# Low parts of the gated layers' weight blocks by an adding DMA instead of a GpSimd subtraction

## The chip, the core and the metric

The kernel runs on one core of one Trainium2 chip. The metric is the device time of one execution in microseconds. The times shown are of three runs. The profile is of one more execution, which has a time of its own.

## The reference

Two decoder layers over a prompt of 1024 tokens and 8 sample tokens, 1032 columns in all, model width 1024. Only the gated feed-forward (`conv_ffn`) that ends each of the two layers is touched by the change:

```python
def conv_ffn(h, buf, w_up, dw, dwb, w_down):        # w_up 1024 x 5632, w_down 2816 x 1024
    u = h @ w_up
    full = jnp.concatenate([buf.astype(u.dtype), u], axis=1)
    gt, val = jnp.split(causal_dwconv(full, dw) + dwb, 2, axis=-1)
    return (jax.nn.silu(gt) * val) @ w_down, full[:, -(FFN_CONV_W - 1):]
```

## The kernel before

All data is fp32. A product of two fp32 matrices is made of three fp32r products: high part of the weights by high and by low part of the data, and low part of the weights by the high part of the data. A high part is a copy that is cast to fp32r, a low part is what the raw value has beyond it.

In a gated layer the weights come in **blocks** of 128x512 numbers, 184 per layer (`NB`). A block has a high and a low half, and blocks lie in turn in three slots of SBUF (`block_of`: `Wh` first half, `Wl`, `Wh` second half; the last four of a layer have places of their own, `lb`). The order of the blocks is fixed by hand: `up(2i)` with 7 blocks, `down(i-1)` with 4, `up(2i+1)` with 7, for i from 1 to 9; then `up(20)`, `up(21)`, `down(9)`, `down(10)`. What is said of a block b by position is said as f, f+1 and so on from the first block of its `up` or `down`.

- `up(q)` makes the q-th 128 gate and the q-th 128 value rows out of seven products (a scheme that saves one of eight products by sums of blocks). Each `half_product` is 24 matmuls of 128x128 by 258 columns. Four of the seven blocks (f+2, f+3, f+5, f+6) are sums of raw blocks, which GpSimd makes in place (`sum_of`).
- `down(i)` takes two finished chunks of 128 rows back to the model width: eight outputs m of 24 matmuls. Outputs 0 to 3 need blocks f and f+1, outputs 4 to 7 need f+2 and f+3.
- For each block: SP loads the raw numbers into one of four units of `wraw`. ScalarE casts them into the high half (`high`, semaphore `b_hi`), after TensorE has released the slot, that is, has used the block three before (`b_used`). GpSimd subtracts the high half from the unit into the low half (`low`, semaphore `b_lo`, line 614). TensorE waits for `b_lo`, then runs the block's matmuls (line 1124 in `up`, line 1196 in `down`). GpSimd's sums are line 619. ScalarE's instructions all bear line 1325, VectorE's lines 1825, 1829 and 1833.
- Each engine works through its own queue in the order in which the code is written. On ScalarE the casts stand between evacuations (`copy_p1`, `copy_p5`), the first tap of the depthwise convolution (`first_tap`), the silu (`gate`) and the cast of the product (`product_hi`). `copy_p1` writes the buffer `ub` that the convolution of the chunk before still reads, so it waits for VectorE's last tap on the gate rows (`gate_last`). VectorE's taps (`tap`, line 1829) come in pairs: 1024 columns of the prompt, then 8 of the samples.

An `up` after an `up` (an **even** one: q = 4, 6, and so on, and the last, 21) has the convolution of the chunk before beside it. An **odd** `up` follows a `down`, which has that convolution beside it. The first, `up(2)`, is of the even kind.

Of the kernel before, what the change touches and what calls it, by code (L numbers as in the profile page):

```python
# [30 lines left out]
P = 128  # L31
# [105 lines left out]
UP_UNIT = (0, 3, 3, 3, 1, 2, 1)  # L137
# [3 lines left out]
def build(nc, x_in, mem_in, wts, memw, cons, rope, selc, par, stc, stf0, stf1, stret,  # L141
          cache_k, cache_v, cmk, cmv, ptab,
          y, o_sbk, o_sbv, o_retp, o_rets, o_cvp, o_cvs, o_ffn0, o_ffn1, o_st0, o_st1, o_mk, o_mv):
    with ExitStack() as ctx:
# [183 lines left out]
        def ss(name):  # L328
# [12 lines left out]
            "b_hi": NB, "b_lo": NB, "b_used": NB, "s_sum": 80, "up_copy": 2 * 20, "up_ev": 8 * 20, "f_x": 8 * SEC, "q_d": 6 * SEC,  # L341
# [53 lines left out]
        def _(sp):  # L395
# [112 lines left out]
            def ffn(l, t0):  # L508
# [60 lines left out]
                if l == 0:  # L569
                    sp.wait_ge(*of_layer(l, "b_lo", NB))  # L570
                    weights(T_W1, T_W1 + 2)
# [20 lines left out]
        def _(pool):  # L592
# [15 lines left out]
            def ffn(l):  # L608

                def low(b, u):  # L610

                    blk = block_of(b)
                    pool.wait_ge(*of_layer(l, "b_hi", b + 1))
                    pool.tensor_tensor(blk[:, HW:2 * HW], units[u], blk[:, 0:HW].bitcast(F32),  # L614
                                       ALU.subtract).then_inc(ss("b_lo"), 1)

                def sum_of(out, a, b, op):

                    pool.tensor_tensor(out, a, b, op).then_inc(ss("s_sum"), 1)  # L619

                def up(q):

                    n, f, landed = q - 2, up_block(q), 16 * up_job(q) + 16
                    u0, u1, u2, u3 = units
# [9 lines left out]
                    pool.wait_ge(*of_layer(l, "b_lo", f + 3))  # L634
# [4 lines left out]
                    pool.wait_ge(*of_layer(l, "b_lo", f + 5))  # L639
                    sum_of(u1, u1, u3, ALU.subtract)  # L640
                    low(f + 5, 2)
                    pool.wait_ge(*of_layer(l, "s_sum", 4 * n + 4))
                    low(f + 6, 1)

                def down(i):

                    for d, u in enumerate(DOWN_UNIT):
                        low(down_block(i) + d, u)
# [30 lines left out]
        def _(pe):  # L679
# [435 lines left out]
            def ffn(l, nk, t0, freed):  # L1115

                def half_product(b, s, xs, fresh):

                    blk = block_of(b)
                    pe.wait_ge(*of_layer(l, "b_lo", b + 1))  # L1120
                    for k in range(KH):
                        for a, (w, x) in enumerate(((0, 0), (0, 1), (HW, 0))):
                            for g in range(2):
                                ins = mm(ps[:, 2 * s + g, 0:NQ], blk[:, w + k * P:w + (k + 1) * P],  # L1124
                                         xs[x][:, k, g * NQ:(g + 1) * NQ], start=fresh and k == 0 and a == 0,
                                         stop=k == KH - 1 and a == 2, skip_group_check=True)
                    ins.then_inc(ss("b_used"), 1)
# [50 lines left out]
                def down(i, bank):  # L1178
# [3 lines left out]
                    for m in range(8):  # L1182
                        if m < 2:
                            bank("AC"[m])
                            bank("BD"[m])
                        else:
                            pe.wait_ge(*of_layer(l, "f_x", 8 * i + (m - 1)))
                        for kk in range(2):
                            b = f + 2 * (m // 4) + kk
                            if m % 4 == 0:  # L1190
                                pe.wait_ge(*of_layer(l, "b_lo", b + 1))
                            col = (m % 4) * P
                            G = rows_r[slot_of(2 * i + kk)]
                            for a, (w, x) in enumerate(((0, 0), (0, 1), (HW, 0))):
                                for g in range(4):
                                    ins = mm(ps[:, 4 * (m % 2) + g, 0:NQ], block_of(b)[:, w + col:w + col + P],  # L1196
                                             G[x][:, g * NQ:(g + 1) * NQ], start=kk == 0 and a == 0,
                                             stop=kk == 1 and a == 2)
                            if m % 4 == 3:
                                ins.then_inc(ss("b_used"), 1)  # L1200
                        if m % 4 != 3:
                            ins.then_inc(ss("q_d"), 1)
# [16 lines left out]
            def last_down():  # L1219
# [11 lines left out]
                for m in range(GRP * KC):  # L1231
                    g, n = m // KC, m % KC
                    if g == 0 and n % 4 == 0:
                        pe.wait_ge(*of_layer(1, "b_lo", NB_RING + 2 * (n // 4) + 2))
# [82 lines left out]
        def _(act):  # L1317
# [255 lines left out]
            def ffn(l, e1, nk, t0, freed):  # L1573
# [25 lines left out]
                def high(b):  # L1599
# [17 lines left out]
                    fn(block_of(b)[:, 0:HW], units[u], ACT.Copy, ss("b_hi"))  # L1617

# [49 lines left out]
                def up(q, c):  # L1668
# [154 lines left out]
        def _(dve):  # L1823
# [439 lines left out]
            def ffn(l, e1, nk, t0, freed):  # L2263
# [80 lines left out]
                def combine(q):  # L2344
# [33 lines left out]
                def up(q, c):  # L2378

                    if c is not None:  # L2380
# [4 lines left out]
                        gated_lo(c)  # L2385
                    combine(q)
# [414 lines left out]
```

## Time and profile before

| | |
|---|---|
| runs | 3368.82, 3369.04, 3370.23 us; median 3369.04 |
| profiled execution | 3365.26 us, span of its profile 3363.3 us |
| mean granted TensorE clock | 0.973 of full speed |
| TensorE busy | 3141.3 us (93%), 21134 matmuls |
| VectorE, ScalarE, GpSimd busy | 2164.8 us (64%), 1058.7 us (31%), 1145.4 us (34%) |
| DMA | 238.56 MB, mean 71 GB/s; none from GpSimd's queue |
| the gated layers | from about 1089 to 1821 us and from about 2621 us to the end |

The span is what the profiled instructions take; the execution's own time is 2 us longer. TensorE is busy nearly throughout, so what matters is each gap of TensorE, who ended it, and how slowly the matmuls run behind it. A row of the timeline gives start and length, and in square brackets the idle time of the engine just before and who ended it.

### The profile page before, as it was taken

The numbers are of one execution on the slowest core, as the hardware profiler recorded it, in microseconds if no ns is written. First come the engines' busy times: TensorE is split into PE (matmuls) and PEld (weight loads), VectorE is DVE, ScalarE is ACT, GpSimd is POOL, SyncE is SP. The second block draws the span as 40 slices with busy tenths as digits, with TensorE's granted clock in tenths as the row PEclk, the third lists the DMA queues.
The fourth block names the chain that finished last, engine by engine and source line by source line (L and its number), as shares of the span: only waits on it lengthen the run. The fifth ranks groups of instructions, "written<-read, shape, count | busy, mean of one in ns | idle before, by whom it ended". The sixth has DMA issues, their size and how long they took to land.

```text
span 3363.3 us, 51204 instructions
## 1 busy us (share of the span) xinstructions
PE 3141.3 (93%) x21134; PEld 2895.9 (86%) x21134; DVE 2164.8 (64%) x3099; ACT 1058.7 (31%) x1605; POOL 1145.4 (34%) x704
## 2 busy tenths in 40 slices
PE   7999997899999999999999999799999899999998
PEld 7888886799589899999999877599679899999997
DVE  5655677543337767657677999651436766766768
ACT  4775222310223333233334222410122333333333
POOL 2112111232023555556662000132013466556662
PEclk9999998899999999999999999899999999999999
DMA  3111445214301111111112010112601111111112
GB/s 134 45 51 44 158 145 188 94 72 191 154 26 43 42 52 45 42 52 42 55 42 60 32 38 13 39 69 112 246 19 50 34 44 55 48 42 49 45 46 76
DMA packets 109178, 238.56 MB, mean 71 GB/s; under 512 B 24042, under 2 KB 31850, under 8 KB 107122
## 3 DMA queue, kind: packets, MB, share of 16 engines
q1 hardware_dynamic: 98962, 222.19, 19.0%
q10 hardware_dynamic: 9984, 13.09, 1.1%
q8 instruction: 167, 2.74, 0.3%
q14 instruction: 65, 0.53, 0.1%
HBM read 218.65 MB, written 17.32 MB: 70 GB/s over the span
## 4 chain that ended last, share of the span: by engine, by line
PE 70%; DVE 20%; issue 5%; ACT 2%; DMA 2%; POOL 1%; SPq 0%; DVEq 0%; ACTq 0%; PEldq 0%; POOLq 0%; PEld 0%
PE ps L686 25%; PE ps L1124 17%; PE ps L1196 14%; DVE row L1829 4%; DVE ca L1829 4%; DVE ub L1825 2%; PE ps L1081 2%; PE ps L1002 2%; PE ps L990 2%; PE ps L1058 2%; PE ps L819 1%; PE ps L789 1%; DVE row L1825 1%; DVE t L1825 1%; DVE junk L2031 1%
## 5 line engine op out<-in xcount | busy, mean ns | idle before, releaser
L601 POOL CAST Wh<-wraw 128x1024 fp32r<-128x1024 f32 x86 | 91.9, 1068 | 1537.7 <-PE ps L686 1161.8
L614 POOL TENSOR_TENSOR Wh<-wraw,Wh 128x512 fp32r<-128x512 f32 x240 | 364.3, 1523 | 425.8 <-ACT Wh L1325 425.8
L686 PE MATMUL ps<-Hh,Wh 128*128 128x344 f32 x1632 | 368.4, 334 | 42.4 <-DVE Hl L1825 17.6
L1825 DVE TENSOR_TENSOR X<-ps,X 128x1032 f32<-128x1032 f32 (+1 forms) x216 | 247.6, 1147 | 229.0 <-PE ps L686 157.9
L686 PE MATMUL ps<-Hl,Wh 128*128 128x344 f32 x1632 | 349.9, 323 | 0.0
L686 PE MATMUL ps<-Hh,Wl 128*128 128x344 f32 x1632 | 347.8, 322 | 0.0
L686 PEld LDWEIGHTS ps<-Hh,Wh 128*128 128x128 f32 x1632 | 277.7, 191 | 70.4 <-issue 32.7
L1124 PE MATMUL ps<-Hh,Wh 128*128 128x258 f32 x1888 | 323.1, 285 | 12.2 <-POOL Wh L614 12.1
L1124 PE MATMUL ps<-Th,Wh 128*128 128x258 f32 x1280 | 235.8, 299 | 63.3 <-POOL Wh L614 60.3
L1325 ACT ACTIVATE Wh<-wraw 128x512 fp32r<-128x512 f32 (+1 forms) x254 | 163.4, 651 | 410.3 <-PE ps L1124 151.5
L1825 DVE TENSOR_TENSOR ub<-ps,ub 128x516 f32<-128x516 f32 x160 | 110.3, 689 | 281.9 <-PE ps L1124 281.9
L1124 PEld LDWEIGHTS ps<-Hh,Wh 128*128 128x128 f32 x1888 | 267.8, 190 | 16.4 <-issue 16.4
L686 PEld LDWEIGHTS ps<-Hl,Wh 128*128 128x128 f32 x1632 | 279.6, 191 | 0.0
L686 PEld LDWEIGHTS ps<-Hh,Wl 128*128 128x128 f32 x1632 | 275.6, 190 | 0.0
L619 POOL TENSOR_TENSOR wraw<-wraw 128x512 f32<-128x512 f32 x160 | 269.1, 1682 | 17.7
L1196 PE MATMUL ps<-rowr,Wh 128*128 128x258 f32 x2016 | 266.1, 283 | 0.0
L1124 PEld LDWEIGHTS ps<-Th,Wh 128*128 128x128 f32 x1280 | 195.7, 204 | 68.8 <-issue 57.2
L1196 PEld LDWEIGHTS ps<-rowr,Wh 128*128 128x128 f32 x2016 | 252.8, 190 | 0.5 <-DVE X L1825 0.4
L1196 PE MATMUL ps<-rowr,Wl 128*128 128x258 f32 x1824 | 248.8, 285 | 0.1
L1829 DVE SCALAR_TENSOR_TENSOR row<-ub,prm,row 128x1024 f32<-128x1024 f32 x176 | 245.1, 1392 | 2.5 <-ACT row L1325 2.5
L614 POOL TENSOR_TENSOR Wl<-wraw,Wl 128x512 fp32r<-128x512 f32 x120 | 178.7, 1489 | 177.7 <-ACT Wl L1325 177.7
L603 POOL TENSOR_TENSOR Wl<-wraw,Wh 128x1024 fp32r<-128x1024 f32 x86 | 235.1, 2734 | 6.9
(300 smaller groups left out, 6181.3 us busy)
## 6 DMA issues: line engine op xcount, KB each, us to landing
wraw<-in_wts SPq DMA_DIRECT2D x248, 256.0 KB, 2.6
wraw<-in_wts SPq DMA_DIRECT2D x100, 512.0 KB, 3.5
cc<-in_cmk SPq DMA_DIRECT2D x16, 1024.0 KB, 10.1
cc<-in_cmv SPq DMA_DIRECT2D x16, 1024.0 KB, 10.7
pg<-in_ck SPq DMA_DIRECT2D x48, 256.0 KB, 2.8
pg<-in_cv SPq DMA_DIRECT2D x48, 256.0 KB, 2.8
mwa<-in_memw SPq DMA_DIRECT2D x16, 512.0 KB, 8.4
mwb<-in_memw SPq DMA_DIRECT2D x16, 512.0 KB, 8.5
```

Of the source, the lines that this page charges most:

```text
L601: pool.tensor_copy(Wh[:, j, :], wraw[:, j, :]).then_inc(w_hi, 1)
L603: pool.tensor_tensor(Wl[:, j, :], wraw[:, j, :], Wh[:, j, :].bitcast(F32), ALU.subtract).then_inc(w_split, 1)
L614: pool.tensor_tensor(blk[:, HW:2 * HW], units[u], blk[:, 0:HW].bitcast(F32), ALU.subtract).then_inc(ss("b_lo"), 1)
L619: pool.tensor_tensor(out, a, b, op).then_inc(ss("s_sum"), 1)
L686: ins = mm(o, w[:, wcol[0], wcol[1]:wcol[1] + P], r, start=first and a == 0, stop=last and a == 2)
L990: ins = mm(ps[:, mk_bank(c), 0:MEM], mws[c % 4][:, k * P:(k + 1) * P], nmem["memT"][:, k, :], start=k == 0, stop=k == KC - 1)
L1002: ins = mm(ps[:, 6 - 2 * half + m, :], nmem["memT"][:, 2 * kk + k, m * P:(m + 1) * P], mws[t % 4][:, k * 512:(k + 1) * 512], start=(kk == ...
L1124: ins = mm(ps[:, 2 * s + g, 0:NQ], blk[:, w + k * P:w + (k + 1) * P], xs[x][:, k, g * NQ:(g + 1) * NQ], start=fresh and k == 0 and a == 0, ...
L1196: ins = mm(ps[:, 4 * (m % 2) + g, 0:NQ], block_of(b)[:, w + col:w + col + P], G[x][:, g * NQ:(g + 1) * NQ], start=kk == 0 and a == 0, stop ...
L1325: ins = act.activation(out, in_, f, **kw)
L1825: ins = dve.tensor_tensor(out, a, b, op)
L1829: ins = dve.scalar_tensor_tensor(out=out, in0=in0, scalar=scalar, in1=in1, op0=op0, op1=op1)
```

## The change

The low half of a gated block is made by two other steps. ScalarE writes the block a second time, negated, into the low half (the output's cast to fp32r makes it minus the high part). Then a DMA from GpSimd's queue adds the raw numbers to it: for blocks that are raw weights straight from HBM, for the four sums of an `up` from the unit that holds the sum. TensorE's waits are split: the high half alone starts a block, its low half is waited for behind the matmuls that use the high half, which now all come first. Units are released when the negated part is written, or, where the adding DMA reads them, when that has landed. Three things move: in an even `up` ScalarE casts block f+3 before the silu (`gate`) and not behind it; a sum of GpSimd goes to another unit (`u0`); VectorE's low part of the product (`gated_lo`) goes behind the first step of `combine`. The semaphore `b_lo` becomes three, and two semaphores of another stage are merged, which moves nothing there.

```diff
-UP_UNIT = (0, 3, 3, 3, 1, 2, 1)
+UP_UNIT = (0, 3, 3, 0, 1, 2, 1)
@@ SP: reload of the units
 def after_up(u, q):
     n, f = q - 2, up_block(q)
+    sp.wait_ge(*low_done(l, f + {0: 3, 3: 2, 2: 5, 1: 6}[u]))
     if u in (0, 3):
-        sp.wait_ge(*of_layer(l, "s_sum", 4 * n + (3 if u == 0 else 4)))
-    else:
-        sp.wait_ge(*of_layer(l, "b_lo", f + (6 if u == 2 else 7)))
+        sp.wait_ge(*of_layer(l, "s_sum", 4 * n + (4 if u == 0 else 3)))
 def after_down(u, i):
-    sp.wait_ge(*of_layer(l, "b_lo", down_block(i) + DOWN_UNIT.index(u) + 1))
+    sp.wait_ge(*negated(l, down_block(i) + DOWN_UNIT.index(u)))
@@ GpSimd
-def low(b, u):
-    blk = block_of(b)
-    pool.wait_ge(*of_layer(l, "b_hi", b + 1))
-    pool.tensor_tensor(blk[:, HW:2 * HW], units[u], blk[:, 0:HW].bitcast(F32), ALU.subtract).then_inc(ss("b_lo"), 1)
+def low(b, src):
...
+    pool.wait_ge(*negated(l, b))
+    pool.dma_start(block_of(b)[:, HW:2 * HW], src, accum_op=ALU.add).then_inc(low_done(l, b)[0], 16)
 def up(q):
-    low(f, 0)
-    low(f + 1, 3)
+    low(f, raw(val, 0))
+    low(f + 1, raw(gate, 1))
     sum_of(u3, u2, u3, ALU.add)
     sum_of(u2, u0, u2, ALU.subtract)
-    low(f + 2, 3)
-    sum_of(u3, u3, u0, ALU.subtract)
-    low(f + 3, 3)
-    low(f + 4, 1)
-    sum_of(u1, u1, u3, ALU.subtract)
-    low(f + 5, 2)
-    low(f + 6, 1)
+    low(f + 2, u3)
+    sum_of(u0, u3, u0, ALU.subtract)
+    low(f + 3, u0)
+    low(f + 4, raw(val, 1))
+    sum_of(u1, u1, u0, ALU.subtract)
+    low(f + 5, u2)
+    low(f + 6, u1)
@@ TensorE, half_product (down alike: both blocks' high halves, then both low halves)
-pe.wait_ge(*of_layer(l, "b_lo", b + 1))
-for k in range(KH):
-    for a, (w, x) in enumerate(((0, 0), (0, 1), (HW, 0))):
...
+pe.wait_ge(*high_done(l, b))
...
+pe.wait_ge(*low_done(l, b))
@@ ScalarE, high and up
 fn(block_of(b)[:, 0:HW], units[u], ACT.Copy, ss("b_hi"))
+fn(block_of(b)[:, HW:2 * HW], units[u], ACT.Copy, ss("b_hi"), scale=-1.0)
...
 copy_p1(q)
+high(f + 3)
 if c is not None:
     gate(c)
-high(f + 3)
 high(f + 4)
```

How the change moves instructions is shown at three places. In these lists `Wh` and `Wl` stand for whole slots, high and low half alike.

TensorE in a `down`, outputs m=3 and m=4, before (`rowr_158` and `rowr_159` are high and low part of the first chunk, `rowr_160` and `rowr_161` of the second):

```order
L1196 MATMUL ps<-rowr_158,Wl 128x258 x4
L1196 MATMUL ps<-rowr_159,Wl 128x258 x4
L1196 MATMUL ps<-rowr_158,Wl 128x258 x4
L1196 MATMUL ps<-rowr_160,Wh 128x258 x4
L1196 MATMUL ps<-rowr_161,Wh 128x258 x4
L1196 MATMUL ps<-rowr_160,Wh 128x258 x4
L1196 MATMUL ps<-rowr_158,Wh 128x258 x4
L1196 MATMUL ps<-rowr_159,Wh 128x258 x4
L1196 MATMUL ps<-rowr_158,Wh 128x258 x4
L1196 MATMUL ps<-rowr_160,Wl 128x258 x4
L1196 MATMUL ps<-rowr_161,Wl 128x258 x4
L1196 MATMUL ps<-rowr_160,Wl 128x258 x4
```

The same place in the change:

```order
L1218 MATMUL ps<-rowr_158,Wl 128x258 x4
L1218 MATMUL ps<-rowr_159,Wl 128x258 x4
L1218 MATMUL ps<-rowr_160,Wh 128x258 x4
L1218 MATMUL ps<-rowr_161,Wh 128x258 x4
L1218 MATMUL ps<-rowr_158,Wl 128x258 x4
L1218 MATMUL ps<-rowr_160,Wh 128x258 x4
L1218 MATMUL ps<-rowr_158,Wh 128x258 x4
L1218 MATMUL ps<-rowr_159,Wh 128x258 x4
L1218 MATMUL ps<-rowr_160,Wl 128x258 x4
L1218 MATMUL ps<-rowr_161,Wl 128x258 x4
L1218 MATMUL ps<-rowr_158,Wh 128x258 x4
L1218 MATMUL ps<-rowr_160,Wl 128x258 x4
```

The first six rows are m=3, the last six m=4. The low half of the first block (`rowr_158` the second time) is now used last but one, so its slot is released 4 matmuls ahead of the end of m=3 and no more 12; the fourth block is in that slot. Its low half (last row) is now wanted 20 matmuls into m=4, where the whole block was wanted 12 matmuls in.

GpSimd in an odd `up` and the `down` behind it, before:

```order
L619 TENSOR_TENSOR wraw<-wraw 128x512 x2
L614 TENSOR_TENSOR Wh<-wraw,Wh 128x512
L619 TENSOR_TENSOR wraw<-wraw 128x512
L614 TENSOR_TENSOR Wh<-wraw,Wh 128x512
L614 TENSOR_TENSOR Wl<-wraw,Wl 128x512
```

and now:

```order
L636 TENSOR_TENSOR wraw<-wraw 128x512 x2
L632 DMA Wh<-wraw 128x512
L636 TENSOR_TENSOR wraw<-wraw 128x512
L632 DMA Wh<-wraw 128x512
L632 DMA Wl<-in_wts 128x512
```

The places are the same: each subtraction has become the issue of an adding DMA, and the sums still stand between them.

ScalarE in an even `up`, from `copy_p1` (`ub<-ps`) to `copy_p5`, before:

```order
L1325 ACTIVATE ub<-ps 128x516
L1325 ACTIVATE row_150<-row_150 128x1032
L1325 ACTIVATE Wh<-wraw 128x512
L1325 ACTIVATE Wl<-wraw 128x512
L1325 ACTIVATE Wh<-wraw 128x512
L1325 ACTIVATE ub<-ps 128x516
```

and now:

```order
L1348 ACTIVATE ub<-ps 128x516
L1348 ACTIVATE Wh<-wraw 128x512 x2
L1348 ACTIVATE row_150<-row_150 128x1032
L1348 ACTIVATE Wl<-wraw 128x512 x2
L1348 ACTIVATE Wh<-wraw 128x512 x2
L1348 ACTIVATE ub<-ps 128x516
```

Every cast is now a pair, and block f+3 (the first `Wh` pair) comes ahead of the silu, but still behind `copy_p1`.

## Rows read from the trace of the kernel before

**Rows 1.** Page, costliest groups: TensorE in `up`; busy, mean ns | idle before, releaser.
```profile
L1124 PE MATMUL ps<-Th,Wh 128*128 128x258 f32 x1280 | 235.8, 299 | 63.3 <-POOL Wh L614 60.3
```

**Rows 2.** Timeline, PE: first and last of the long waits; start, length, [idle before].
```profile
1108.19 0.80 PE L1124 MATMUL ps<-Th,Wh 128*128 128x258 f32 x2 [3.22 <-POOL Wh L614]
...
3283.64 0.48 PE L1124 MATMUL ps<-Th,Wl 128*128 128x258 f32 x2 [2.97 <-POOL Wl L614]
```

**Rows 3.** Timeline, PE, 1400 to 1480 us: a down, an odd and an even up.
```profile
1412.66 3.05 PE L1196 MATMUL ps<-rowr,Wh 128*128 128x258 f32 x24
1415.59 1.73 PE L1196 MATMUL ps<-rowr,Wl 128*128 128x258 f32 x12
...
1425.82 0.40 PE L1124 MATMUL ps<-Hh,Wh 128*128 128x258 f32 x2
...
1431.61 0.40 PE L1124 MATMUL ps<-Hh,Wl 128*128 128x258 f32 x2
...
1452.32 0.48 PE L1124 MATMUL ps<-Hh,Wh 128*128 128x258 f32 x2 [0.28 <-POOL Wh L614]
...
1458.43 0.48 PE L1124 MATMUL ps<-Th,Wh 128*128 128x258 f32 x2 [2.97 <-POOL Wh L614]
...
1459.05 1.06 PE L1124 MATMUL ps<-Th,Wh 128*128 128x258 f32 x4
```

**Rows 4.** Timeline, ScalarE, the same stretch (ACTq: its DMA issue).
```profile
1412.91 0.63 ACT L1325 ACTIVATE Wl<-wraw 128x512 fp32r<-128x512 f32 x1 [2.31 <-PE ps L1196]
...
1428.10 0.63 ACT L1325 ACTIVATE Wl<-wraw 128x512 fp32r<-128x512 f32 x1 [2.84 <-POOL wraw L619]
...
1454.68 0.60 ACT L1325 ACTIVATE ub<-ps 128x516 f32<-128x516 f32 x1 [4.56 <-DVE ftl L1833]
...
1456.13 0.62 ACT L1325 ACTIVATE Wh<-wraw 128x512 fp32r<-128x512 f32 x1
1456.65 0.62 ACT L1325 ACTIVATE Wl<-wraw 128x512 fp32r<-128x512 f32 x1
...
1460.72 0.34 ACTq L1655 DMA_DIRECT2D out_ffn<-ftl  x1
```

**Rows 5.** Timeline, GpSimd, the same stretch.
```profile
1413.62 1.91 POOL L614 TENSOR_TENSOR Wl<-wraw,Wl 128x512 fp32r<-128x512 f32 x1 [6.62 <-ACT Wl L1325]
...
1425.34 1.29 POOL L614 TENSOR_TENSOR Wh<-wraw,Wh 128x512 fp32r<-128x512 f32 x1 [8.54 <-ACT Wh L1325]
1426.78 2.73 POOL L619 TENSOR_TENSOR wraw<-wraw 128x512 f32<-128x512 f32 x2
...
1430.82 1.28 POOL L619 TENSOR_TENSOR wraw<-wraw 128x512 f32<-128x512 f32 x1
...
1449.89 2.28 POOL L614 TENSOR_TENSOR Wh<-wraw,Wh 128x512 fp32r<-128x512 f32 x1
1452.25 2.29 POOL L619 TENSOR_TENSOR wraw<-wraw 128x512 f32<-128x512 f32 x1
...
1456.89 1.40 POOL L614 TENSOR_TENSOR Wh<-wraw,Wh 128x512 fp32r<-128x512 f32 x1 [2.35 <-ACT Wh L1325]
```

**Rows 6.** Timeline, VectorE, the same stretch: taps of the even up.
```profile
1448.70 2.32 DVE L1829 SCALAR_TENSOR_TENSOR row<-ub,prm,row 128x1024 f32<-128x1024 f32 x1
1450.95 1.25 DVE L1829 SCALAR_TENSOR_TENSOR row<-stf,prm,row 128x8 f32<-128x8 f32 x1
1452.12 1.27 DVE L1829 SCALAR_TENSOR_TENSOR row<-ub,prm,row 128x1024 f32<-128x1024 f32 x1
...
1454.48 0.16 DVE L1833 COPY ftl<-ub 128x10 f32<-128x10 f32 x1
...
1455.75 0.22 DVE L1829 SCALAR_TENSOR_TENSOR row<-stf,prm,row 128x8 f32<-128x8 f32 x1
```

**Rows 7.** DMA issues: line engine op, count, KB each, median us to landing.
```profile
wraw<-in_wts SPq DMA_DIRECT2D x248, 256.0 KB, 2.6
wraw<-in_wts SPq DMA_DIRECT2D x100, 512.0 KB, 3.5
```

More of the change, by code:

```diff
@@ L271, in build, with low_done, high_done, negated @@
         units = [wraw[:, u // 2, (u % 2) * HW:(u % 2 + 1) * HW] for u in range(4)]
+        def low_done(l, b):
+            return of_layer(l, f"b_lo{b % 3}", 16 * (b // 3 + 1))
+        def high_done(l, b):
+            return of_layer(l, "b_hi", 2 * b + 1)
+        def negated(l, b):
+            return of_layer(l, "b_hi", 2 * b + 2)
         def block_of(b):
@@ L569, in ffn @@
                 if l == 0:
-                    sp.wait_ge(*of_layer(l, "b_lo", NB))
+                    sp.wait_ge(*negated(l, NB - 1))
                     weights(T_W1, T_W1 + 2)
@@ L1119, in half_product @@
                     blk = block_of(b)
-                    pe.wait_ge(*of_layer(l, "b_lo", b + 1))
+                    pe.wait_ge(*high_done(l, b))
                     for k in range(KH):
-                        for a, (w, x) in enumerate(((0, 0), (0, 1), (HW, 0))):
+                        for x in range(2):
                             for g in range(2):
-                                ins = mm(ps[:, 2 * s + g, 0:NQ], blk[:, w + k * P:w + (k + 1) * P],
-                                         xs[x][:, k, g * NQ:(g + 1) * NQ], start=fresh and k == 0 and a == 0,
-                                         stop=k == KH - 1 and a == 2, skip_group_check=True)
+                                mm(ps[:, 2 * s + g, 0:NQ], blk[:, k * P:(k + 1) * P], xs[x][:, k, g * NQ:(g + 1) * NQ],
+                                   start=fresh and k == 0 and x == 0, stop=False, skip_group_check=True)
+                    pe.wait_ge(*low_done(l, b))
+                    for k in range(KH):
+                        for g in range(2):
+                            ins = mm(ps[:, 2 * s + g, 0:NQ], blk[:, HW + k * P:HW + (k + 1) * P],
+                                     xs[0][:, k, g * NQ:(g + 1) * NQ], start=False, stop=k == KH - 1,
+                                     skip_group_check=True)
                     ins.then_inc(ss("b_used"), 1)
@@ L1187, in down @@
                             pe.wait_ge(*of_layer(l, "f_x", 8 * i + (m - 1)))
[L1188 to L1200, printed above, removed]
+                        col = (m % 4) * P
+                        for w in range(2):
+                            for kk in range(2):
+                                b = f + 2 * (m // 4) + kk
+                                if m % 4 == 0:
+                                    pe.wait_ge(*(low_done if w else high_done)(l, b))
+                                G = rows_r[slot_of(2 * i + kk)]
+                                for x in range(2 - w):
+                                    for g in range(4):
+                                        ins = mm(ps[:, 4 * (m % 2) + g, 0:NQ], block_of(b)[:, w * HW + col:w * HW + col + P],
+                                                 G[x][:, g * NQ:(g + 1) * NQ], start=w == 0 and kk == 0 and x == 0,
+                                                 stop=w == 1 and kk == 1)
+                                if m % 4 == 3 and w:
+                                    ins.then_inc(ss("b_used"), 1)
                         if m % 4 != 3:
@@ L1233, in last_down @@
                     if g == 0 and n % 4 == 0:
-                        pe.wait_ge(*of_layer(1, "b_lo", NB_RING + 2 * (n // 4) + 2))
+                        for kk in range(2):
+                            pe.wait_ge(*low_done(1, NB_RING + 2 * (n // 4) + kk))
                     if m == 4:
@@ L2350, in combine @@
                     dve.wait_ge(*of_layer(l, "b_used", f + 4))
+                    dve.wait_ge(*of_layer(l, "f_conv", conv_at(q - 1, "val_last")))
                     tt_(v1, part(3), g0, ALU.add, ss("up_ev"))
+                    if between is not None:
+                        gated_lo(between)
                     dve.wait_ge(*of_layer(l, "b_used", f + 5))
@@ L2384, in up @@
                         gated(c)
-                        gated_lo(c)
-                    combine(q)
+                    combine(q, c)
                 def down(i, c):
```

33 lines of the change are left out of this document (18 added, 15 removed).

## The prediction

> **What bounds the kernel now.** The page comes first. TensorE is busy 93% of the span, so only its gaps in the gated layers can be won, and anything that opens new gaps there costs. The costliest group of `up` [rows 1] shows who ends them: 60.3 us of idle time were ended by GpSimd's subtraction. The timeline of TensorE alone, read through both layers, says that this is one wait that recurs: about 3 us in front of block f+3 of every even `up` and of `up(2)` and `up(21)`, 11 per layer, 22 in all, from the first to the last of [rows 2]. In front of f+2 there are 0.28 us more [rows 3]. So some 22 x 3.25 = 71 us are there to be won. Behind a wait a group of four matmuls can take 1.06 us [rows 3], twice its usual time; I leave what the lower clock costs out of the sum and let it widen the range.
>
> Why f+3 is late is read from the other engines' timelines of the same `up`. ScalarE sat idle until VectorE's copy to `ftl` and ran `copy_p1` at 1454.68; behind it come the silu and, at 1456.13, the cast of f+3 [rows 4]. GpSimd subtracted at 1456.89, and TensorE went on at 1458.43 [rows 5, 3]. VectorE was late because it and GpSimd hold each other up: taps of 1024 columns take 1.27 us or 2.32 us, taps of 8 columns 0.22 or 1.25 us [rows 6], and the subtraction beside them 2.28 us instead of 1.29 [rows 5].
>
> A block of `up` lasts 24 matmuls: two blocks lie 5.79 us apart [rows 3], so 2.89 us each and 0.1206 us a matmul. This pace sets all deadlines below.
>
> **What a low part costs now and then.** Before: a subtraction of about 1.3 us, then TensorE may start. After: a second pass on ScalarE (two casts in a row start 0.52 us apart and last 0.62 us [rows 4]), GpSimd's issue, and a transfer. The trace shows neither an adding DMA nor any DMA of GpSimd's, so I need two prices. **A**, from the negated part to the landed sum: a plain load of the same 256 KB from SP lands after 2.6 us [rows 7], which is the lower bound, since the adding transfer moves no less. It also reads its target, twice the bytes; a 512 KB load takes 3.5 us [rows 7]. **I**, what the issue keeps of GpSimd's queue: at least 0.34 us as on ScalarE's queue [rows 4], at most the 1.29 us of the subtraction that it replaces [rows 5], as it moves no data through GpSimd. I take the middle, I = 0.8, and A = 3.5 + (0.8 - 0.34) = 4.0 us. Upper bound of A: 3.5 + 0.9 for one more pass over 256 KB (the difference of the two loads) + 1.3 for the issue = 5.7.
>
> The Trainium skill's page "DMA: Bandwidth & Descriptors" (Anatomy of one DMA — SWDGE (gpsimd) path) gives a DMA from GpSimd's queue 2.0 us plus its bytes at 436 GB/s, without an add; for 256 KB that makes an estimate of 2.6 us. By it the sum below would come out as in the fast rival; no row of GpSimd's queue is here to test it.
>
> **The sum, place by place.** T is when a part of the program ends on TensorE.
>
> *Middle of a `down`* (20 of them). Output m=3 ends at T = 1412.66 + 12 x 0.1206 = 1414.1 [rows 3]; the merged row holds 12 matmuls of m=3 and 12 of m=4. Before, the slot was released at 1412.66, the cast began 0.25 us later, the subtraction at 1413.62 ended at 1415.5, and TensorE took the block at 1415.59 [rows 4, 5, 3]: just in time, at most 0.1 us lost. In the change the slot is released 4 matmuls ahead of T, at T - 0.48. Cast from T - 0.23, negated part done 0.52 + 0.62 later at T + 0.91, transfer from T + 1.0, landed T + 1.0 + A = T + 5.0. Wanted 20 matmuls into m=4, at T + 2.4. A new wait of 2.6 us, 2.5 more than before. 20 x 2.5 = **+50 us**. The last `down` of each layer begins with a block in the same position: 2.6 us, and 4.4 where layer 2's end wants both low halves at once: **+7**.
>
> *Odd `up`* (18). Block f+1 gets its slot as above and GpSimd issues its transfer at T + 1.0, where the subtraction began at 1425.34, before T = 1425.82 [rows 5, 3]. The two sums behind it (2.73 us [rows 5]) end at T + 1.0 + 0.8 + 2.73 = T + 4.53. The cast pair of f+2 fits beside the second (it began when the first sum ended, 1428.10 [rows 4]). Landed T + 4.55 + 4.0 = T + 8.55; wanted T + 2 x 2.89 + 16 x 0.1206 = T + 7.71: wait 0.84. Then issue 0.8, third sum 1.28 [rows 5], cast pair 1.24: f+3 leaves at T + 7.9, lands T + 11.9, wanted T + 11.4: 0.5. 18 x 1.3 = **+24 us**.
>
> *Even `up`* (22 with the first and the last). With the subtractions gone only two or three sums still stand beside VectorE's first taps. Of the three clashes (about 1.05, 1.03 and 1.03 us, long form minus short [rows 6]) I give back 1.3 us, so `copy_p1` starts at 1453.4. The cast of f+3 starts 0.5 later and ends at 1454.5; TensorE wants it 2.89 us after f+2, at 1452.04 + 2.89 = 1454.9, so the wait in front of the block is gone. But the negated part ends at 1455.04, the low half lands at 1459.1, and is wanted 16 matmuls into the block, at 1456.86: a wait of 2.25 us in its middle, against 3.25. 22 x (-1.0) = **-22 us**.
>
> *At nothing:* ScalarE's 368 extra passes (368 x 0.52 = 191 us) lie in its idle time, 31% busy, except where the chains above count them; without that cover each would delay TensorE by its 0.52 us. The second read of raw weights (208 of 368 blocks, 55 MB) runs beside a DMA load far from its top. SP gets some units later, as it now waits for transfers, but a unit is wanted again several blocks on, a slack above the 2.6 us of a load. The start of each layer makes its first blocks one after the other as before.
>
> Sum: 50 + 7 + 24 - 22 = +59 us. The profiled execution took 3365.3 us, 3.8 below the median of the runs, so 3424 against its own time, and **3428 us** against the median.
>
> **The rivals.**
>
> *The transfer is quick, and the change wins.* With A = 2.6 the `down` costs 20 x (1.2 - 0.1) = 22 us, the odd `up` nothing, the ends 2, and the even `up` waits 0.85 us in place of 3.25: 22 x -2.4 = -53. Sum -29: 3340 us; with clock regained, less. For it: a plain load does land after 2.6 us. Against: the add reads its target too, and software issues it. The sum changes its sign at about A = 3.1, where the middle of the `down` loses 20 x 1.6 = 32, the odd `up` 8, and the even `up` gains 22 x 1.9 = 42.
>
> *The issue is held up or dear.* GpSimd's issue might collide with VectorE as its subtractions did, by some 1 us [rows 5]: I = 1.8, A = 5.0. Then the `down` loses 20 x 3.5 = 70, the odd `up` 2.8 + 1.4 us, 18 x 4.2 = 76, the ends 9, and the even `up` gains nothing: +155, 3524 us. For it: the collisions in rows 5 and 6. Against: those are instructions that read data through GpSimd, and an issue reads none. By the Trainium skill's page "SBUF — State Buffer" (Who interferes with whom) VectorE shuts out descriptor writing only in its two-port modes, which it does not run with two inputs from SBUF; the rows here show no issue to test that on.
>
> *The gains and losses cancel*, A near 3.1: within 7 us of the median.
>
> **How the numbers follow.** The likeliest case (A from 3.3 to 4.6, own range 3382 to 3470) has 0.42, the dear one 0.21, the quick one 0.30, the tie 0.07. A measurement of this kernel can tell 0.2%, 7 us. So faster 0.30, same 0.07, slower 0.63. Low end: the quick rival less 8 us of clock, 3332. High end: the dear rival, 3524; beyond it lies A = 5.7 with I = 1.29, some +180 us.
>
> **What would show it.** Right: waits of 2 to 3 us on TensorE in front of a low half (one matmul group into a block) in the middle of every `down`, about 1 us in odd `up`s, 2 us in even ones; the DMA issues showing 3.5 to 4.5 us to landing; 8-column taps at 0.22 us more often. Wrong: landings under 3 us and `down`s without a gap (quick rival); GpSimd's issues over 1.5 us and gaps in f+1 and f+2 of odd `up`s (dear rival); gaps in front of high halves, which would mean that ScalarE has become the bound.

## The result and the profile after

The changed kernel takes **3559.4 us** (median of four runs, 3554.7 to 3566.0), the kernel before beside it 3368.9: a ratio of **1.057** (95% interval 1.055 to 1.059), 190 us slower. Forecast were 3428 us and a range from 3332 to 3524. The direction was right, the size was not.

The page of the changed kernel: busy time by engine, the queue of GpSimd's DMAs (packets, MB, share of 16 engines), the chain that ended last, and two rows of the DMA issues (count, KB each, median us to landing).

```profile
span 3560.9 us, 51501 instructions
PE 3210.9 (90%) x21134; PEld 2946.1 (83%) x21134; DVE 2050.1 (58%) x3099; ACT 1241.9 (35%) x1973; POOL 874.3 (25%) x704
q0 software_dynamic: 52992, 96.49, 16.2%
PE 54%; DVE 15%; DMA 14%; issue 6%; ACT 5%; POOL 4%; SPq 0%; ACTq 0%; DVEq 0%; PEldq 0%; PEld 0%; POOLq 0%
wraw<-in_wts SPq DMA_DIRECT2D x248, 256.0 KB, 4.7
Wh<-in_wts POOLq DMA_DIRECT2D x120, 256.0 KB, 4.8
```

Two things can be read here at once. DMA is 14% of the chain that ended last; before, it had 2% (and GpSimd 1%). And SP's own loads of 256 KB, which the change does not touch, went from 2.6 us [rows 7] to 4.7. TensorE ran the same 21134 matmuls, in 3210.9 us of busy time instead of 3141.3: +69.6 us. The span grew by 197.6 us (from 3363.3), so 128.0 us are new idle time.

Where the idle time lies is told by the groups of TensorE, with the idle time before them and its releasers at the end of each row. The kernel after; L1218 is `down`, L1140 the high and L1145 the low halves of `up`:

```profile
L1218 PE MATMUL ps<-rowr,Wh 128*128 128x258 f32 x2016 | 319.4, 302 | 51.2 <-DMA Wh<-in_wts 51.2
L1218 PE MATMUL ps<-rowr,Wl 128*128 128x258 f32 x1824 | 297.2, 303 | 60.5 <-DMA Wl<-in_wts 60.4
L1145 PE MATMUL ps<-Hh,Wh 128*128 128x258 f32 x944 | 135.9, 286 | 19.4 <-DMA Wh<-in_wts 16.1 <-DMA Wh<-wraw 3.2
L1145 PE MATMUL ps<-Th,Wh 128*128 128x258 f32 x640 | 98.8, 298 | 53.5 <-DMA Wh<-wraw 48.6 <-DMA Wh<-in_wts 4.1
L1145 PE MATMUL ps<-Th,Wl 128*128 128x258 f32 x320 | 49.1, 298 | 9.4 <-DMA Wl<-wraw 9.4
```

The same view of the kernel before, for `down`:

```profile
L1196 PE MATMUL ps<-rowr,Wh 128*128 128x258 f32 x2016 | 266.1, 283 | 0.0
L1196 PE MATMUL ps<-rowr,Wl 128*128 128x258 f32 x1824 | 248.8, 285 | 0.1
```

The `down`s, which had no idle time, now have 111.7 us, all of it ended by the adding DMAs, and a matmul in them takes 302 ns instead of 283. The `up`s barely move: the wait of [rows 1] is gone, its successor stands in L1145, and over all groups of `up` idle time goes from 89.6 to 99.5 us. So the 197.6 us are 112 in the `down`s, 10 in the `up`s, 6 elsewhere, and 70 of longer busy time.

One `down` of the changed kernel on TensorE (start, length, [idle before]):

```profile
1511.35 0.74 PE L1218 MATMUL ps<-rowr,Wl 128*128 128x258 f32 x4 [0.33 <-DMA Wl<-in_wts]
1515.31 1.23 PE L1218 MATMUL ps<-rowr,Wh 128*128 128x258 f32 x4 [3.22 <-DMA Wh<-in_wts]
1516.34 1.92 PE L1218 MATMUL ps<-rowr,Wl 128*128 128x258 f32 x8
...
1520.28 1.14 PE L1218 MATMUL ps<-rowr,Wl 128*128 128x258 f32 x8
...
1531.72 0.75 PE L1218 MATMUL ps<-rowr,Wl 128*128 128x258 f32 x4 [3.03 <-DMA Wl<-in_wts]
```

There are two long waits in it, not one: at the start (1515.31) and in the middle (1531.72). Eight matmuls behind the first wait take 1.92 us, eight later ones 1.14. What GpSimd issued for these blocks, in its timeline:

```profile
1506.20 0.87 POOL L632 DMA_DIRECT2D Wl<-in_wts  x1 [4.16 <-ACT Wl L1348]
1507.73 0.87 POOL L632 DMA_DIRECT2D Wh<-in_wts  x1 [0.67 <-ACT Wh L1348]
...
1527.32 0.86 POOL L632 DMA_DIRECT2D Wl<-in_wts  x1 [14.23 <-ACT Wl L1348]
```

and SP's queue beside it:

```profile
1506.85 1.51 SPq L409 DMA_DIRECT2D wraw<-in_wts  x3
...
1527.05 0.33 SPq L409 DMA_DIRECT2D wraw<-in_wts  x1
```

The transfer issued at 1507.73 is there at 1515.31, 7.6 us later, and three loads of SP began around its issue. The one of 1527.32 is there at 1531.72, 4.4 us later, and a load of SP began 0.27 us ahead of it. The view of that source line has 368 issues; shown are the first of its groups (duration ns min/median/max) and its last line, which is over all of them:

```profile
L632 POOL DMA_DIRECT2D Wh<-in_wts x120: 862/867/1224, 1083.0 to 3495.2; - x120
...
DMA to landing us min/median/max: 3.3/4.7/7.8
```

Windows over the two gated layers (us, busy time of each engine with instructions, granted clock, DMA share, GB/s), before and after:

```profile
1086.00:1790.00 704.00, 660.36 (x5239) 652.72 (x5240) 484.03 (x504) 228.20 (x314) 403.70 (x261) 0.97 0.14 47
2590.00:3330.00 740.00, 694.05 (x5518) 685.81 (x5518) 522.90 (x554) 247.08 (x338) 415.75 (x267) 0.98 0.14 46
```

```profile
1083.00:1885.00 802.00, 696.08 (x5262) 676.89 (x5261) 427.12 (x502) 318.04 (x494) 270.80 (x261) 0.94 0.50 101
2660.00:3525.00 865.00, 756.59 (x5653) 735.82 (x5652) 480.23 (x561) 345.84 (x530) 284.45 (x270) 0.95 0.47 97
```

The DMA engines were busy 14% of the stretch and are now busy 47 to 50%, while GB/s only doubled; the granted clock fell from 0.97 and 0.98 to 0.94 and 0.95.

### The profile page after: what moved, and what is told of

It reads as the page before. It is cut to its first block, busy times and chain, and to the rows that moved or that the text cites. A ratio compares the mean times of both kernels' runs of the same rounds, so it can differ in the third digit from the quotient of the medians.

```text
span 3560.9 us, 51501 instructions
## 1 busy us (share of the span) xinstructions
PE 3210.9 (90%) x21134; PEld 2946.1 (83%) x21134; DVE 2050.1 (58%) x3099; ACT 1241.9 (35%) x1973; POOL 874.3 (25%) x704
## 3 DMA queue, kind: packets, MB, share of 16 engines
q0 software_dynamic: 52992, 96.49, 16.2%
## 4 chain that ended last, share of the span: by engine, by line
PE 54%; DVE 15%; DMA 14%; issue 6%; ACT 5%; POOL 4%; SPq 0%; ACTq 0%; DVEq 0%; PEldq 0%; PEld 0%; POOLq 0%
PE ps L702 26%; PE ps L1218 11%; DMA Wh<-in_wts 4%; DMA Wh<-wraw 4%; DVE ca L1853 3%; DMA Wl<-wraw 3%; DVE row L1853 3%; POOL wraw L636 2%; PE ps L1145 2%; DMA Wl<-in_wts 2%; DVE ub L1849 2%; ACT Wh L1348 2%; PE ps L1140 2%; PE ps L1097 2%; PE ps L1018 2%
## 5 line engine op out<-in xcount | busy, mean ns | idle before, releaser
L1348 ACT ACTIVATE Wh<-wraw 128x512 fp32r<-128x512 f32 (+1 forms) x494 | 287.9, 633 | 500.8 <-PE ps L1218 232.7
L1218 PE MATMUL ps<-rowr,Wh 128*128 128x258 f32 x2016 | 319.4, 302 | 51.2 <-DMA Wh<-in_wts 51.2
L1218 PE MATMUL ps<-rowr,Wl 128*128 128x258 f32 x1824 | 297.2, 303 | 60.5 <-DMA Wl<-in_wts 60.4
L702 PEld LDWEIGHTS ps<-Hh,Wh 128*128 128x128 f32 x1632 | 278.6, 192 | 69.9 <-issue 33.2
L1218 PEld LDWEIGHTS ps<-rowr,Wh 128*128 128x128 f32 x2016 | 289.9, 208 | 56.1 <-DMA Wh<-in_wts 56.0
L1218 PEld LDWEIGHTS ps<-rowr,Wl 128*128 128x128 f32 x1824 | 265.7, 208 | 66.5 <-DMA Wl<-in_wts 66.3
L632 POOL DMA_DIRECT2D Wh<-in_wts x120 | 105.1, 876 | 494.5 <-ACT Wh L1348 478.4
L1348 ACT ACTIVATE Wl<-wraw 128x512 fp32r<-128x512 f32 x240 | 138.0, 623 | 245.6 <-PE ps L1218 99.6
L1140 PE MATMUL ps<-Hh,Wh 128*128 128x258 f32 x944 | 192.0, 285 | 3.2 <-ACT Wh L1348 3.2
L1140 PE MATMUL ps<-Hl,Wh 128*128 128x258 f32 x944 | 191.4, 284 | 0.0
L702 PE MATMUL ps<-Hh_s,Wh 128*128 128x344 f32 x768 | 164.8, 323 | 0.0
```

The lines of the kernel that those rows point to most:

```text
L632: pool.dma_start(block_of(b)[:, HW:2 * HW], src, accum_op=ALU.add).then_inc(low_done(l, b)[0], 16)
L702: ins = mm(o, w[:, wcol[0], wcol[1]:wcol[1] + P], r, start=first and a == 0, stop=last and a == 2)
L1140: mm(ps[:, 2 * s + g, 0:NQ], blk[:, k * P:(k + 1) * P], xs[x][:, k, g * NQ:(g + 1) * NQ], start=fresh and k == 0 and x == 0, stop=False, s ...
L1218: ins = mm(ps[:, 4 * (m % 2) + g, 0:NQ], block_of(b)[:, w * HW + col:w * HW + col + P], G[x][:, g * NQ:(g + 1) * NQ], start=w == 0 and kk ...
L1348: ins = act.activation(out, in_, f, **kw)
```

## The experiments

The main theory was a chain: slot released, ScalarE's two passes, issue, landing, each with the length seen in the trace. Rivals were the second ScalarE pass, SP's later unit reloads, traffic that collides, and the addition itself. The kernel before, run beside them, took 3370.0 (e1 to e4), 3372.2 (e5 to e8) and 3370.3 us (e9, e10). Where idle time is given by place, it is summed over TensorE's timeline, layer 0 / layer 1. Differences between runs of different groups are good to a few us, as these three medians show.

### e1_order: the moved work alone

Kernel before, with the three moves that came along with the change, and GpSimd still subtracting:

```diff
-pe.wait_ge(*of_layer(l, "b_lo", b + 1))
-for a, (w, x) in enumerate(((0, 0), (0, 1), (HW, 0))):
+pe.wait_ge(*high_done(l, b))
+for x in range(2):
...
+pe.wait_ge(*low_done(l, b))
...
+high(f + 3)
 if c is not None:
     gate(c)
-high(f + 3)
...
-        gated_lo(c)
-    combine(q)
+    combine(q, c)
```

(the first part is `half_product`'s, and `down` likewise; then ScalarE's order; then VectorE's: `combine` now calls `gated_lo` behind its first step)

> The kernel before with only the moved work: matmuls with the high half first, split waits, the cast of f+3 ahead of the silu, the product's low part behind the first step of combine; low parts still by GpSimd's subtraction, no second pass on ScalarE, no adding DMA. Chain theory (the loss comes from the length of the way from a released slot to a landed low half): without the long way the moved work pays. The wait of 3.25 us in front of f+3 shrinks to about 0.3 us in 22 places, the middle of the downs stays without a wait (low half ready 1.8 to 2.4 us into m=4, wanted at 2.4): 3290 to 3320 us. Traffic theory (the loss comes from the adding DMAs slowing all DMAs): the same. If the moved work itself costs (the slot released 1 us later in a down), the downs show gaps and the time is 3369 or more.

Measured: **3298.2 us**, 0.978 of before (0.976 to 0.980). The group of [rows 1] now reads

```profile
L1132 PE MATMUL ps<-Th,Wh 128*128 128x258 f32 x640 | 130.9, 286 | 20.0 <-ACT Wh L1339 20.0
```

and each even `up` waits 1.0 us in front of f+3 in place of 3 (0.3 were expected; the time is as expected). The moves belong to the change but not to its transport; they are worth 72 us, and the transport costs all the more: 261 us against this kernel.

### e8_add: the second ScalarE pass without the DMA

e1 with the negated pass on all 184 blocks; GpSimd adds in place of the DMA:

```diff
-    pool.tensor_tensor(blk[:, HW:2 * HW], units[u], blk[:, 0:HW].bitcast(F32), ALU.subtract)
+    pool.tensor_tensor(blk[:, HW:2 * HW], units[u], blk[:, HW:2 * HW].bitcast(F32), ALU.add)
```

> All of the change but its transport: the moved work, and the second, negated ScalarE pass on all 184 blocks; but GpSimd adds raw and negated part by a tensor_tensor in place of the adding DMA, so no DMA is added and no memory read twice. Compare with 3298 of the moved work alone. Transport theory (the loss is the time from issue to landing of the adding DMA, 3.3 to 7.8 us, and what it collides with): the second pass costs its 0.5 us only where the low half is the late one, 20 to 60 places: 3300 to 3330. Rival (the second ScalarE pass on the chain is a large part of the loss): 3380 to 3450.

Measured: **3299.7 us** (0.978; 0.976 to 0.979), the same as e1. TensorE in `down`, and the window over layer 0:

```profile
L1210 PE MATMUL ps<-rowr,Wh 128*128 128x258 f32 x2016 | 291.1, 283 | 0.6 <-DVE X L1840 0.6
L1210 PE MATMUL ps<-rowr,Wl 128*128 128x258 f32 x1824 | 273.9, 286 | 6.3 <-DVE X L1840 6.3
```

```profile
1086.00:1780.00 694.00, 667.48 (x5432) 659.61 (x5433) 506.57 (x517) 329.17 (x506) 418.15 (x268) 1.00 0.16 49
```

The extra ScalarE passes cost nothing here, where no transfer hangs on them; in the change the order of the two passes is worth 58 us (e2). Everything that separates 3299.7 from 3559.4 comes with the DMA: issue, landing, source, the units and releases that it needs, and what it does to other transfers.

### e9_plain: the same DMAs without the addition

```diff
-    pool.dma_start(block_of(b)[:, HW:2 * HW], src, accum_op=ALU.add)
+    pool.dma_start(block_of(b)[:, HW:2 * HW], src)
```

> The changed kernel with its 368 added DMAs as plain copies: the addition is left out, so the low halves hold the raw weights and the output is not the reference's; queue, bytes, waits and sources are unchanged. In the changed kernel a 2048-byte packet of the adding DMA takes 178 ns, one of a plain load 84 ns, and a DMA lands 4.7 us (median) after its issue. Adding theory (the addition in the DMA engine is what makes landing late and crowds SP's loads): landing falls to 2.6 to 3.3 us, SP's 256-KB loads from 4.7 back to about 3, gaps in the middle of a down from 3.1 to 1.0 to 1.7 us, its start to 0.3 to 0.6, time 3340 to 3400. Queue theory (GpSimd's queue and its descriptors make it late, or a second stream of 256 KB at the same time, added to or not): landing 4.2 to 4.7 us, time 3500 to 3560.

Measured: **3385.8 us**, 1.005 of before (1.003 to 1.007). The page, the view of the issuing line and TensorE in `down`:

```profile
q0 software_dynamic: 52992, 96.49, 9.7%
wraw<-in_wts SPq DMA_DIRECT2D x248, 256.0 KB, 3.6
Wh<-wraw POOLq DMA_DIRECT2D x120, 256.0 KB, 2.6
```

```profile
L632 POOL DMA_DIRECT2D Wh<-in_wts x120: 530/530/699, 1087.4 to 3324.8; - x120
...
DMA to landing us min/median/max: 2.3/3.3/6.0
```

```profile
L1218 PE MATMUL ps<-rowr,Wh 128*128 128x258 f32 x2016 | 301.2, 290 | 21.2 <-DMA Wh<-in_wts 21.2
L1218 PE MATMUL ps<-rowr,Wl 128*128 128x258 f32 x1824 | 281.5, 292 | 38.8 <-DMA Wl<-in_wts 38.8
```

The addition alone is **174 us of the 260**. With the same packets and bytes the queue took 9.7% of the engines' time in place of 16.2%: a packet 99 ns (0.097 x 16 x 3387.0 us / 52992) against 174 ns with the addition. The issue takes 0.53 instead of 0.87 us, landing 3.3 instead of 4.7, and SP's loads come back to 3.6. Time and landing are as the adding theory had them; the `down`s wait more than it had (middles 2.0 us each, starts 1.1), and SP's loads stay above 3. The rest, 86 us above e8, is what 368 copies of 256 KB cost on this path without any addition, with the units and releases that go with them: 53 us of it is idle time in the `down`s (60.0 against 6.9) and 28 is TensorE's longer busy time; the `up`s have none of it (45.0 against 44.3).

### e5_release: SP reloads a unit only when the low half has landed

```diff
 def after_down(u, i):
-    sp.wait_ge(*negated(l, down_block(i) + DOWN_UNIT.index(u)))
+    sp.wait_ge(*low_done(l, down_block(i) + DOWN_UNIT.index(u)))
```

(likewise at the end of layer 0)

> The changed kernel, its adding DMAs still reading device memory a second time; only SP waits longer: the reload of a unit behind a down section waits until the low half of its block has landed, as in the kernel whose downs read the SBUF units, and not only until ScalarE's negated pass is done. Collision theory (SP's reloads, let go by the negated pass at the same moment as GpSimd issues its adding DMA, share the DMA engines with it): the downs behave as with SBUF units, gaps in the middle of a down about 2.1 us, at its start 0.3 to 0.6, time 3475 to 3495. Source theory (it is the second read of device memory that makes the adding DMA slow): gaps of 3.1 us in the middle stay, time 3545 to 3560. Against the longer wait itself: units that come later could delay the ups' first high pass, gaps at the start of even ups would then grow above the 0.3 us of now.

Measured: **3508.7 us**, 1.039 (1.036 to 1.041): between the two theories, 51 us of gain. Its four runs spread from 3497 to 3522, so the gain is good to some 10 us.

```profile
wraw<-in_wts SPq DMA_DIRECT2D x248, 256.0 KB, 3.9
L1219 PE MATMUL ps<-rowr,Wh 128*128 128x258 f32 x2016 | 310.2, 296 | 24.5 <-DMA Wh<-in_wts 24.4
L1219 PE MATMUL ps<-rowr,Wl 128*128 128x258 f32 x1824 | 290.8, 298 | 53.2 <-DMA Wl<-in_wts 53.1
```

At the starts of the `down`s idle time fell from 26.4 / 23.7 to 10.4 / 11.9 us, in the middles only from 30.6 / 31.0 to 28.3 / 27.0. A *longer* wait on SP makes the kernel faster: the reload that the negated part lets go runs into the adding transfers. SP's loads take 3.9 us instead of 4.7, although the DMA engines are as busy as in the change (0.52 and 0.50 of windows over the two layers, against 0.50 and 0.47): it is the moment that counts, not the mean load. The `up`s lose 8 us (107.7 against 99.5).

### e3_units: the downs' adding DMAs read the SBUF units

With the release of e5, and in `down`:

```diff
-    low(down_block(i) + d, raw(at + d // 2, d % 2))
+    low(down_block(i) + d, units[DOWN_UNIT[d]])
```

> The changed kernel with the downs' adding DMAs reading the units in SBUF and not HBM a second time; a unit is then reloaded only when its low part has landed. HBM reads fall by 88 x 256 KB = 23 MB. Traffic theory: landings and loads of the downs get shorter by 0.5 us and more, 3520 to 3540 us. Chain theory: the way from released slot to landed half is as long as before, and units come free later: 3555 to 3590 us, the gaps in the middle of the downs stay at 3.0 us.

Measured: **3474.4 us**, 1.030 (1.028 to 1.032).

```profile
L1218 PE MATMUL ps<-rowr,Wh 128*128 128x258 f32 x2016 | 302.6, 291 | 13.9 <-DMA Wh<-wraw 13.7
L1218 PE MATMUL ps<-rowr,Wl 128*128 128x258 f32 x1824 | 281.6, 292 | 37.6 <-DMA Wl<-wraw 37.6
```

The starts lose 6.3 / 3.4 us and the middles 21.0 / 20.5. Against e5, which has the same waits on SP, only the source differs: reading the weights a second time from device memory costs 34 us in the `down`s, give or take the spread of e5. Of the 85 us between this kernel and the change, the release has 51, taken in this order; the other source without the later release was not run.

### e4_order: another order of the units in down

```diff
-DOWN_UNIT = (0, 3, 2, 1)
+DOWN_UNIT = (3, 0, 2, 1)
+UP_LOAD = (0, 3, 2, 1)
```

> The changed kernel with the downs' first two blocks in swapped units (3 and 0 in place of 0 and 3), so that the load for the first block no longer waits for the landing of the up's f+3 but for that of f+2, some 4 us earlier. Unit theory (the starts of the downs, about 25 us of gaps per layer, are late because units are reloaded only after landings): gaps there fall to some 10 us per layer, 3525 to 3540 us. Chain or traffic theory alone: the second block's slot is what is late, the starts stay at 25 us per layer and the time within 10 us of 3559.

Measured: 3547.1 us, 1.052 (1.049 to 1.055), 12 us under the change, at the edge of the noise; the starts of the `down`s lost 25.3 / 24.0 us, as in the change. The theory that block f of the `down` waits for a unit which is loaded last fell. With e5, where units come later still and the time falls, the late unit is not what costs, although ScalarE does stand waiting for one.

### e2_swap: the negated pass first

```diff
-    fn(block_of(b)[:, 0:HW], units[u], ACT.Copy, ss("b_hi"))
     fn(block_of(b)[:, HW:2 * HW], units[u], ACT.Copy, ss("b_hi"), scale=-1.0)
+    fn(block_of(b)[:, 0:HW], units[u], ACT.Copy, ss("b_hi"))
```

> The changed kernel with ScalarE's two passes swapped: the negated one first, then the high one. The transfer may start 0.52 us sooner in each block, nothing else moves on the DMA engines. Chain theory: each of the roughly 90 waits for a landing whose block has its slot late (middle of the downs, f+3 of even ups, starts of downs) shrinks by about 0.5 us: 3500 to 3525 us, the gap in the middle of a down from 3.0 to 2.5 us. Traffic theory: landings end when the engines get to them, not when they start; 3550 to 3560 us.

Measured: 3501.6 us, 1.038 (1.037 to 1.040). The time is as expected, the place is not: the `up`s gained (their idle time fell from 99.5 to 75.3 us) and TensorE's busy time fell by 33 us, while the middles of the `down`s kept 29.1 / 29.8 us although their DMAs could leave 0.5 us earlier. The trace says how: f+3 of a `down` landed 4.8 us after its issue, in the change 4.3 (medians of 18 `down`s), so the transfer that left earlier arrived no sooner, as the traffic theory has it. One load of SP's was under way beside each; the order was not tried without it.

### e6_split, e7_cast, e10_split_cast: which move gives e1 its 72 us

Kernel before with parts of e1's edit: e6 has TensorE's part alone, e7 ScalarE's alone, e10 both. ScalarE's is

```diff
 copy_p1(q)
+high(f + 3)
 if c is not None:
     gate(c)
-high(f + 3)
```

and TensorE's, in `half_product` (`down` likewise),

```diff
-pe.wait_ge(*of_layer(l, "b_lo", b + 1))
+pe.wait_ge(*high_done(l, b))
...
+pe.wait_ge(*low_done(l, b))
```

> The kernel before with one of the three moves alone: TensorE multiplies all high halves first and waits for the low half apart; ScalarE's and VectorE's order as before, low halves by GpSimd's subtraction. Theory 1 (the 3.3 us gap before block f+3 of the even ups is a chain of silu, high pass, subtraction; each move takes a piece off it): the split takes off one subtraction, 1.3 of the 3.0 to 3.3 us on 20 places of some 3.0, and the second gap, and leaves most: 3320 to 3345. Rival (the split does all of what the three moves together gained): 3298 to 3305. Rival (the split alone gains nothing, the high half is what is late): 3360 to 3372.

> The kernel before with one move alone: ScalarE makes the high half of block f+3 ahead of the silu pass. The silu pass takes 1.27 us in the timeline and stands before the cast that TensorE's 3 us gap ends on. Theory 1 (chain): the gap in the 20 even ups shrinks by about 1 us to 2.0, and 20 x 1.0 to 1.3 makes 3342 to 3350. Rival (the cast waits for its unit, not for ScalarE): no gain, 3365 to 3372. Rival (this move is the whole gain of the three): 3298 to 3310.

> The kernel before with two of the three moves: TensorE's high halves first with the wait for the low half apart, and ScalarE's high pass of block f+3 ahead of the silu pass; VectorE's order as before. Alone the split gave 28 us (3344) and the cast nothing (3371); all three gave 3298. Theory (the chain that a split leaves ends on the high half, so that the cast's move starts to count only behind the split): 20 gaps of 2.0 us fall to 0.7, 3298 to 3315, and VectorE's move is worth under 15 us. Rival (VectorE's move is the missing part): 3335 to 3345.

Measured: e6 **3344.1** us (0.991; 0.989 to 0.993), e7 **3371.0** (0.999; 0.998 to 1.001), e10 **3346.9** (0.993; 0.990 to 0.995). The split gave what was expected, the cast nothing, alone or behind the split: two of three expectations fell. (The silu pass of that timeline took 1.06 us; 1.27 is a tap of VectorE's.) TensorE in e10, the group and one of eleven such waits per layer:

```profile
L1132 PE MATMUL ps<-Th,Wh 128*128 128x258 f32 x640 | 136.6, 296 | 70.7 <-DVE ub L1839 50.7 <-ACT Wh L1339 20.0
```

```profile
1459.43 0.50 PE L1132 MATMUL ps<-Th,Wh 128*128 128x258 f32 x2 [2.30 <-DVE ub L1839]
```

The wait for the cast did fall, to the 20.0 us of e1, but a wait for VectorE took its place: TensorE reaches block f+5 earlier and stands there 2.3 us, 50.7 us in all, until the first step of `combine`, which `gated_lo` holds up. The third move takes that away: 3346.9 to 3298.2, 49 us. So the split alone shows 28 us of the 72 and the cast alone none; VectorE's move alone was not run.

## Why the prediction was wrong

**In the `up`s the sum held, the places only in part.** Odd `up`s were to wait 24 us in sum, and wait 13.4 / 11.3. But f+2 was to have 15 of it and has 5.4, f+3 was to have 9 and has 9.6, and the other 10 us stand at f+1 and f+5, where no wait was forecast: that the sum met is partly luck. Even `up`s and the two single ones of each layer (`up(2)` and `up(21)`) were to gain 22 us and gained 15.5 (idle time 89.6 before, 74.1 after). In front of the low half of f+3 they were to wait 2.25 us each and wait 1.5, since the transfer landed after 3.3 us there (below) and not after 4.0; what this saved, and more, went to waits at other blocks. VectorE was to get time back, and did: the groups of its taps after the change, whose means were 1392 and 809 ns before (the short one is the 0.22 or 1.25 us of [rows 6]),

```profile
L1853 DVE SCALAR_TENSOR_TENSOR row<-ub,prm,row 128x1024 f32<-128x1024 f32 x176 | 226.5, 1287 | 2.5 <-ACT row L1348 2.5
...
L1853 DVE SCALAR_TENSOR_TENSOR row<-stf,prm,row 128x8 f32<-128x8 f32 x176 | 73.4, 417 | 0.0
```

All in all the `up`s were forecast at +2 us and lost 10.

**The middle of the `down`** was forecast at 2.6 us in each of 20 and is 30.6 + 31.0 = 61.6 us, 3.1 each: the term of 50 was 12 short. The wait was right in kind and A a little low: the transfer that counts there, f+3's, landed after 4.3 us (median of 18) and not 4.0. Over all 368 the median is 4.7, and the bounds of 2.6 and 5.7 do not hold the 7.8 us at the top. I was well met: 0.87 against 0.8.

**"A slack above the 2.6 us of a load" failed**, the first large miss. SP's later units and the second read were costed at nothing, as work beside "a DMA load far from its top". That load was the 14% of before. With 368 transfers whose packets take 174 ns it is half of the engines' time, SP's load lands after 4.7 us, and the adding DMA beside it after up to 7.8. At the starts of the `down`s this is 50 us that had no term. In e5 these 50 us fall to 22, in e3 to 10. The landings by place, read from the traces issue by issue, show the same (median us from issue to landing; in brackets how many of SP's loads were under way meanwhile in most of the 18 or 20 cases):

| block | change | e5 | e3 | e9 (no addition) |
|---|---|---|---|---|
| f+3 of even `up`s and `up(21)`, from SBUF | 3.3 [0] | 3.3 [0] | 3.3 [0] | 2.3 [0] |
| f+3 of `down(0)` to `down(8)`: the middle | 4.3 [1] | 4.0 [0] | 3.3 [0] | 3.2 [1] |
| f+1 of the same `down`s: the start | 6.2 [4 or 5] | 4.9 [2 or 3] | 4.0 [2 or 3] | 4.7 [4] |

The transfers of the `down`s read SBUF in e3 and device memory in the other three. With no load of SP's under way the addition costs 1.0 us (first row) and the source 0.7 (e5 against e3 in the second); at the start of a `down` the later reload alone takes 1.3 us off the landing. In time, 51 us return when the reload stays away from the landing, 34 more when the second read does. The prediction priced each transfer by itself and never asked what it does to the others.

**The clock left out of the sum** was the second large miss: +69.6 us of TensorE's busy time for the same matmuls. [Rows 3] showed the sign, four matmuls in 1.06 us behind a wait, and the prediction let it widen the range only; yet the range has 8 us for it, at the low end, and nothing at the high end, which is the *dear* rival alone. TensorE waits, and behind the wait it runs at the lower of its two levels, 1.2 in place of 2.4 GHz, as at 1516.34. In the gated layers the granted clock is 1.00 in e8, 0.97 and 0.98 before, 0.94 and 0.95 in the change: it goes with the idle time in these kernels. By the clock's records 286 us of the span ran at the lower level, 186 before and 137 in e8. TensorE was busy in 232 of the 286 and in 138 of the 186: 94 us more at half speed are worth 47 of the 70; the other 23 are not taken apart. No run changed the clock alone, so its share is worked out, not shown.

So, forecast against measured: `down`s and the ends of the layers 57 and 118 (12 in the middles, 50 at the starts), `up`s 2 and 10, busy time 0 and 70. That is 59 against the 197.6 us by which the spans differ.

**The rivals.** The *quick* one (A = 2.6, 3340 us) does not come even without the addition: e9 lands after 3.3 us, 2.6 from SBUF, and still takes 3386. The prediction's terms fit it roughly: by A = 3.2 the middle of a `down` should wait 1.8 us and waits 2.0, and f+3 of an even `up` waits 0.9, where 0.85 were forecast for A = 2.6 (it landed after 2.3). What e9 loses lies again where the sum had no term, 21 us at the starts of the `down`s. The turning point at A = 3.1 is not tested by it, as its landings differ by place. By the Trainium skill's page "DMA: Bandwidth & Descriptors" (Anatomy of one DMA — SWDGE (gpsimd) path) the estimate was 2.6 us without an add; e9's copies from SBUF agree with 2.6 (their median). The *dear* one came nearest, 3524, for the wrong reason: issues are 0.87 us, not 1.8. By "SBUF — State Buffer" (Who interferes with whom) of the Trainium skill VectorE here does not shut out descriptor writing; issues of 862 to 867 ns, minimum to median of the group shown, and 1224 at most, beside VectorE's two-input work agree.

## What to carry to other kernels

Price a new transfer twice: by its own time to landing, and by what its packets do to every transfer that now runs beside it; the load on the DMA engines to reason from is the one *after* the change, at the moment of the transfer and not on average. When a change brings both new work and a new order, run the order alone: here it is worth 72 us by itself, and the version that beats both kernels (e1, 3298 us) keeps it and drops the transport. A wait that comes too early can cost more than one that comes late: a reload let go at the moment in which a critical transfer starts was 51 us.

## What the runs showed of the hardware

- An adding DMA of 256 KB landed after 4.7 us (median; 3.3 to 7.8), the same copy without the addition after 3.3 (2.3 to 6.0). Its packets took 174 ns against 99 (mean of all, small ones included).
- With no load of SP's under way, an adding DMA landed after 3.3 us from SBUF (the change, f+3 of even `up`s) and 4.0 from device memory (e5, middle of the `down`s); the plain copy from SBUF after 2.3 (e9).
- The addition also lengthened the issue on GpSimd's queue: 0.87 against 0.53 us.
- Plain loads of another queue went from 2.6 to 4.7 us beside the adding transfers, and to 3.6 beside plain ones, with the engines busy 47 to 50% and 37 to 39% of the stretch. The busy share alone does not tell it: in e5 they were busy 50 to 52%, and the loads took 3.9 us.
- With the adding DMA fed from device memory in place of SBUF, the kernel was 34 us slower at equal waits (e5 against e3).
